# A decoder layer's expert gathers: from 128 tokens and one expert each to four tokens and 32 experts each

## The chip, the cores and the metric

The kernel runs on one core of one Trainium2 chip. The metric is the device time of one execution in microseconds (us), the median of the runs. Engines are named as in the profile: PE is TensorE (PEld its weight loads), DVE is VectorE, ACT is ScalarE, POOL is GpSimd, SP is SyncE.

## The reference

One layer on x of 512 tokens by 1024, all float32. After a norm, one projection feeds a short gated convolution (half of the mixer's channels) and a sparse attention of 8 heads with three branches; both are normed, projected and added to x. Then comes the expert mixer, which takes most of the time:

```python
q = (xt @ wq).reshape(t, 8, 2, 128)
sc = einsum('thcd,hcnd->thcn', q, subkeys)          # 128 keys in each half
sv, si = top_k(sc, 16)                              # per half
best, bi = top_k(sv[..., 0, :, None] + sv[..., 1, None, :], 16)
eidx = i1 * 128 + i2                                # 8 heads x 16 = 128 experts a token
gate = softmax(best)
h = einsum('td,tkd->tk', xc, u[ec]);  a = gc * gelu(h)
out = einsum('tk,tkd->td', a, v[ec])                # u, v: 16384 rows of 1024
```

The sum is added to the residual stream and a last norm gives the output.

## The kernel before

The tokens are worked in four tiles of 128. The **front** of a tile is its attention, the output projection, the second norm, the queries and the choice of experts (`keys`, `cand`, `place`, `gates` for each of the 8 heads, on DVE; together "top-k" here). The projections of all tokens, the convolution and the front of tile 0 run first, with no gather. From then on the **gathers** run: tile t's 128 gathers, one for each of a token's 128 experts, with the front of tile t+1 spread between them.

**A gather** is one indirect DMA that POOL issues (line 572). Partition p is token p, and gets the 8 KB row (u beside v) of its k-th expert, so a gather moves 1 MB. `ring` has 8 slots (`RING`), so a gather may be issued when the one eight before it has been used. There are 512 of them.

**Four gathers make a group** (`GRP`), and two groups fill the ring. DVE takes the dot product of u with the token's own x for each of the four (`group`, line 1376; the dot also reads out an accumulator), then five small steps on [128 x 4] values for the gelu and the gate (lines 1379 to 1387), the third of which ACT follows with a tanh (line 737). ACT builds three diagonal matrices from the results (line 742), PE multiplies the v halves of three gathers by them into `acc` in PSUM (line 1020), and DVE adds the fourth into `xh` itself (line 1392). In short:

```python
# DVE, group(i, q), lines 1373 to 1393
for j in range(GRP):
    dve.wait_ge(landed[s], 16 * i + 16)
    v.tensor_tensor_reduce(ring[:, s, 0:D], ring[:, s, 0:D], xt, ...)
... five small steps ...
v.scalar_tensor_tensor(xh[:, t % 2, :], ring[:, q * GRP + GPE, D:2 * D], pa[:, q, GPE:GPE + 1], xh[:, t % 2, :], ...)
# PE, group(i, q), lines 1017 to 1024
for j in range(GPE):
    pe.wait_ge(diag_ready, 2 * GPE * i + GPE * q + j + 1)
    for half in range(2):
        ins = nc.tensor.matmul(acc[:, half, :], diag[:, j, :], ring[:, q * GRP + j, D + half * 512:D + (half + 1) * 512], ...)
    ins.then_inc(combined, 1)
# POOL, lines 567 to 571: slot j of a group is free after combined (j < 3) or vcombined (j = 3)
```

A float32 matmul with 512 columns shows as two MATMUL rows in the trace; they are called **passes** here. So a group has 12 passes on PE, and a slot of the first three is free after four more of them.

**The order** of the work is written out by tables: `front_plan` and `schedule` put each step of a front in a gap between two groups, on PE, ACT and DVE alike, and `run_plan` (line 1445) walks them, so that each engine does a group and then the steps of its gap. SP loads the weights of the queries (`wq`, 512 KB a half head) through `stream` with 7 slots, 43 loads.

Of the kernel before, what the change touches and what calls it, by code (L numbers as in the profile page):

```python
# [30 lines left out]
P = 128  # L31
# [20 lines left out]
GPE = 3  # L52
ITERS = KTOT // RING
SLOTS = 4
WQ_SLOTS = 7
KEYS = 5
# [13 lines left out]

GAPS = 2 * ITERS - 1
START = 20
# [8 lines left out]
def half_at(t, i):  # L81

    return i if t % 2 == 0 else 1 - i

# [26 lines left out]
def first_topk(n):  # L111


    h = n // 3
    return (19 + n // 2 if h == 0 else START + (n - 3) // 2 if h == 1 else
            START + 3 + (n - 6) * 15 // 17)


def later_topk(n):

    half = 3 * PH // 2
    return GAPS - half + n if n < half else GAPS + (n - half) * 3 // 2


def front_plan(cmp=0, topk=later_topk):
# [3 lines left out]

    plan = [{"pe": [], "act": [], "dve": []} for _ in range(2 * GAPS)]  # L130

    def put(gap, engine, *step):
        plan[gap][engine].append(step)

# [31 lines left out]
    put(14, "pe", "ya", 1)  # L166
    put(15, "dve", "norm2")
    put(15, "pe", "x2_turn")
    put(16, "act", "x2_turned")
    put(16, "dve", "x2_scale")  # L170
    step = 1 if topk is first_topk else 2
    for h in range(PH):
        put(17 + step * h, "act", "pq_out", h)
        put(17 + step * h, "pe", "ps", h)
        put(18 + step * h, "act", "ps_out", h)
    for h in range(PH):
        put(16 + step * h, "pe", "pq", h)
    for n in range(3 * PH):
        gap, h = topk(n), n // 3
        put(gap, "dve", ("keys", "cand", "place")[n % 3], h)  # L180
        if n % 3 == 1:
            put(gap, "act", "best_exp", h)
        if n % 3 == 2:
            put(gap, "dve", "gates", h)
# [21 lines left out]
def schedule():  # L206


    plan, first = front_plan(), front_plan(4, first_topk)
    conv_plan(first)  # L210
    engines = ("pe", "act", "dve")
    done = [("place", 0), ("gates", 0)]
    ahead = [{e: [(0, s) for s in gap[e]] for e in engines} for gap in first[:START]]
    ahead.append({"pe": [], "act": [], "dve": [(0, s) for s in done]})
    inside = [[{e: [] for e in engines} for _ in range(GAPS)] for _ in range(TILES)]
    for t in range(TILES):
        for gap in range(GAPS):
            for e in engines:
                own = first[START + gap] if t == 0 else plan[GAPS + gap]
                inside[t][gap][e] += [(t, s) for s in own[e] if t or s not in done]  # L220
                if t < TILES - 1:
                    inside[t][gap][e] += [(t + 1, s) for s in plan[gap][e]]
    for t in range(1, TILES):
        inside[t][1]["dve"].append((t - 1, ("final_norm",)))
    return ahead, inside
# [5 lines left out]
def wide_order():  # L231

    names = ["kc", "vc", "ks", "kw", "q0", "q1", "q2", "q3", "va", "vb", "gt", "hidk", "hidv", "kcc", "vcc"]
    for gap in AHEAD + [gap for tile in INSIDE for gap in tile]:
        for t, step in gap["pe"]:
            if step[0] == "cmp_scores":
                names += [("sc", t, 0), ("sc", t, 1)]
            elif step[0] == "cmp_values":
                names += [("oc", t)]
            elif step[0] in ("scores", "yc", "ya", "pq", "ps"):  # L240
                names += [(step[0], t, step[1])]
    return {name: n for n, name in enumerate(names)}


def turn_order():

    names = ["gt", "hid"]
    for gap in AHEAD + [gap for tile in INSIDE for gap in tile]:
        for t, step in gap["pe"]:
# [6 lines left out]
            elif step[0] == "x2_turn":  # L256
                names += [("x2", t, 0), ("x2", t, 1)]
# [3 lines left out]
def layer(nc, A, out):  # L261
    WIDE, TURN, wq = wide_order(), turn_order(), wq_plan()
    with ExitStack() as ctx:
# [1284 lines left out]
```

## Time and profile before

| | |
|---|---|
| time, median of 3 runs | 1744.66 us (1742.77 to 1745.06) |
| span of the profiled execution | 1737.0 us; what lies around it, against the median: 7.7 us |
| busy: PE, DVE, ACT, POOL | 1281.5, 1343.8, 300.9, 633.6 us |
| gathers: packets' bytes | 536.9 MB of 590.5 MB |
| mean granted clock of PE | 0.866 of 2.4 GHz |

The time of the profiled execution itself is its span, and the 7.7 us around it are the median's distance from it; they are taken as unchanged. Busy time is a sum over the engine's instructions. The granted clock has two levels, 2.4 and 1.2 GHz, and its mean over a stretch is between 1 and 0.5. A row of a timeline has a start, a duration, engine, line and operation, and in brackets the idle time before it and what ended it.

### The profile page before, as it was taken

What the parts mean: (1) busy time and instruction counts of PE and PEld (TensorE: products, weight loads), DVE (VectorE), ACT (ScalarE), POOL (GpSimd) and SP (SyncE); (2) the same over time, 40 slices, a digit from 0 to 9 for tenths busy, and PEclk for the clock granted to TensorE, in tenths of its full rate; (3) what the DMA queues carried; (4) which work ended last, traced back from release to release, by engine and by line L of the source; (5) the groups of instructions that cost most, each with busy time, mean ns of one, the idle gap of its engine ahead of it and who ended that gap; (6) DMA issues with size and microseconds to landing.
All of it is one profiled execution on the core that took longest, in us unless ns stands there. A gap on an engine that the chain in (4) does not pass through costs nothing.

```text
span 1737.0 us, 14724 instructions
## 1 busy us (share of the span) xinstructions
PE 1281.5 (74%) x4284; PEld 706.3 (41%) x4284; DVE 1343.8 (77%) x3433; ACT 300.9 (17%) x922; POOL 633.6 (36%) x534
## 2 busy tenths in 40 slices
PE   6999868777876767887767677887777656666666
PEld 5878634333443433443334333443444322222222
DVE  4235678999888888999788789988788787786666
ACT  4224111210111111221111112311111111111110
POOL 0000033443433434443443434444434344444442
PEclk9999979879888888998888879988888888888887
DMA  6350698989899999998999999889999899999996
GB/s 248 99 182 25 224 382 341 386 320 345 334 386 390 372 361 381 367 363 329 409 397 390 375 350 388 335 344 357 400 377 381 359 379 386 381 379 372 373 377 252
DMA packets 88554, 590.53 MB, mean 340 GB/s; under 512 B 10400, under 2 KB 11040, under 8 KB 22560
## 3 DMA queue, kind: packets, MB, share of 16 engines
q0 software_dynamic: 73728, 536.90, 78.5%
q1 hardware_dynamic: 14752, 52.76, 8.2%
q8 instruction: 32, 0.52, 0.1%
q14 instruction: 42, 0.34, 0.1%
HBM read 586.48 MB, written 2.10 MB: 339 GB/s over the span
## 4 chain that ended last, share of the span: by engine, by line
PE 33%; DVE 28%; DMA 27%; POOL 6%; issue 4%; ACT 2%; SPq 0%; DVEq 0%; ACTq 0%; POOLq 0%
DMA ring<-uv_dram,idx 27%; PE acc L1020 20%; DVE ring L1376 12%; POOL ring L572 6%; PE acc L806 4%; PE wide L806 3%; DVE xh L1392 2%; PE wide L979 2%; ACT diag L742 1%; ACT pth L737 1%; DVE nmax L1210 1%; PE wide L999 1%; PE wide L855 1%; DVE pt L1381 1%; DVE si L1227 1%
## 5 line engine op out<-in xcount | busy, mean ns | idle before, releaser
L1020 PE MATMUL acc<-ring,diag 128*128 128x512 f32 x1536 | 853.0, 715 | 412.6 <-ACT diag L742 412.5
L572 POOL DMA_INDIRECT ring<-uv_dram,idx x512 | 626.1, 1223 | 906.0 <-PE acc L1020 809.5
L1376 DVE CUSTOM_DVE_ANT_0 ring<-ring,xn 128x1024 f32<-128x1024 f32 x508 | 603.7, 1222 | 176.2 <-DMA ring<-uv_dram,idx 173.7
L1020 PEld LDWEIGHTS acc<-ring,diag 128*128 128x128 f32 x1536 | 342.8, 231 | 874.5 <-issue 437.3
L737 ACT ACTIVATE pth<-pt 128x4 f32<-128x4 f32 x127 | 26.1, 205 | 1049.0 <-DVE pt L1383 1049.0
L1392 DVE SCALAR_TENSOR_TENSOR xh<-ring,pa,xh 128x1024 f32<-128x1024 f32 x127 | 163.1, 1285 | 4.5
L742 ACT ACTIVATE diag<-ident,pa 128x128 f32<-128x128 f32 x381 | 125.3, 392 | 58.0 <-DVE pa L1387 58.0
L999 PEld LDWEIGHTS wide<-probs,stream 128*128 128x128 f32 x1024 | 118.8, 192 | 11.5 <-issue 11.5
L999 PE MATMUL wide<-probs,stream 128*128 128x128 f32 x1024 | 119.5, 275 | 0.0
L1093 DVE TENSOR_TENSOR w_lo<-stream,w_hi 128x1024 fp32r<-128x1024 f32 x22 | 26.8, 1222 | 44.5 <-ACT w_hi L602 44.4
L1385 DVE SCALAR_TENSOR_TENSOR pt<-pth,ph 128x4 f32<-128x4 f32 x127 | 20.6, 162 | 34.5 <-ACT pth L737 34.5
L917 PEld LDWEIGHTS att_ps<-vtok,probsT 128*128 128x128 f32 x320 | 40.6, 192 | 12.4 <-issue 11.0
L682 ACT ACTIVATE probs<-wide,nmax 128x128 f32<-128x128 f32 (+3 forms) x64 | 33.8, 528 | 50.6 <-DVE nmax L1210 48.8
L556 POOL COPY ring<-ring 128x512 f32<-128x512 f32 x1 | 0.6, 613 | 114.6 <-ACT ring L650 114.6
L1376 DVE DVE_READ_ACCUMULATOR2_ANT ph<- 128x1 f32 x508 | 41.1, 81 | 0.0
L917 PE MATMUL att_ps<-vtok,probsT 128*128 128x64 f32 x320 | 39.3, 270 | 0.3 <-ACT probsT L691 0.3
L806 PE MATMUL acc<-xn_hi,w_hi 128*128 128x512 f32 x96 | 38.6, 402 | 0.0
L806 PE MATMUL acc<-xn_hi,w_lo 128*128 128x512 f32 x96 | 37.5, 391 | 0.0
L806 PE MATMUL acc<-xn_lo,w_hi 128*128 128x512 f32 x96 | 37.5, 390 | 0.0
L1227 DVE FIND_INDEX8 si<-sv,keys_s 128x8 uint32<-128x128 f32 x128 | 34.9, 285 | 0.0
L1210 DVE TENSOR_REDUCE nmax<-wide 128x1 f32<-128x128 f32 (+3 forms) x64 | 31.4, 491 | 2.2
L1223 DVE MAX8 sv<-keys_s 128x8 f32<-128x128 f32 x128 | 30.6, 281 | 2.0 <-ACT keys_s L586 1.9
(206 smaller groups left out, 1129.6 us busy)
## 6 DMA issues: line engine op xcount, KB each, us to landing
stream<-wq_dram SPq DMA_DIRECT2D x43, 512.0 KB, 8.6
stream<-wpack_dram SPq DMA_DIRECT2D x30, 512.0 KB, 4.1
ring<-uv_dram,idx POOLq DMA_INDIRECT x512, 8.7
w_out_sb<-w_out_dram SPq DMA_DIRECT2D x2, 2048.0 KB, 8.1
ring<-x_dram SPq DMA_DIRECT2D x4, 512.0 KB, 6.6
xh<-x_dram SPq DMA_DIRECT2D x4, 512.0 KB, 10.6
out_dram<-xn SPq DMA_DIRECT2D x4, 512.0 KB, 6.3
subk<-subk_dram SPq DMA_DIRECT2D x1, 1024.0 KB, 9.3
```

What stands on the lines that cost most here:

```text
L572: nc.gpsimd.indirect_dma_start(out=ring[:, n % RING, :], out_offset=None, in_=A["uv"], in_offset=bass.IndirectOffsetOnAxis(ap=idx[:, t % 2 ...
L737: nc.scalar.activation(pth[:, q, :], pt3[:], ACT.Tanh, scale=GELU_C).then_inc(tanh_ready, 1)
L742: nc.scalar.activation(diag[:, j, :], ident[:], ACT.Copy, scale=pa[:, q, j:j + 1]).then_inc(diag_ready, 1)
L806: ins = nc.tensor.matmul(banks[:, use % 2, :], w[a][:, c, :], xn[b][:, c, :], start=(c == 0 and (a, b) == parts[0]), stop=(c == DC - 1 and ...
L917: ins = nc.tensor.matmul(att_ps[:, b, h * HD:(h + 1) * HD], probsT[:, n % 2, kb * P:(kb + 1) * P], vtok[:, kb, b, (h // HPG) * HD:(h // HP ...
L979: ins = nc.tensor.matmul(wide[:, use % 2, :], lhs, w_out[:, c + CC * (name == "ya"), i * 512:(i + 1) * 512], start=(c == 0), stop=(c == CC ...
L999: ins = nc.tensor.matmul(wide[:, use % 2, a * P:(a + 1) * P], w[:, c, :], xT2[:, c * P:(c + 1) * P], start=(c == 0 and p == 0), stop=(c == ...
L1020: ins = nc.tensor.matmul(acc[:, half, :], diag[:, j, :], ring[:, q * GRP + j, D + half * 512:D + (half + 1) * 512], start=start and j == 0 ...
L1210: v.tensor_reduce(nmax[:, n:n + 1], wide[:, use % 2, 0:(t + 1) * P], AX_X, ALU.max, negate=True).then_inc(max_ready, 1)
L1227: ins = v.max_index(inds[:, k:k + 8], vals[:, k:k + 8], src)
L1376: v.tensor_tensor_reduce(ring[:, s, 0:D], ring[:, s, 0:D], xt, 1.0, 0.0, ALU.mult, ALU.add, ph[:, q, j:j + 1]).then_inc(h_ready, 1)
L1392: v.scalar_tensor_tensor(xh[:, t % 2, :], ring[:, q * GRP + GPE, D:2 * D], pa[:, q, GPE:GPE + 1], xh[:, t % 2, :], ALU.mult, ALU.add).then ...
```

## The change

A gather now has **experts on the partitions**: four tokens times 32 experts, which are two heads' 16 each. A tile still has 128 gathers of 1 MB, in four passes over the heads (`PASSES`, each of 32 gathers) and again in groups of four. What follows from that:

- The top-k results of two heads ([tokens x 32]) are turned on PE into columns of indices and gates (`q_turn`, `indices_out`), so the first gather of a tile needs two heads instead of one.
- Each partition of a gather needs another token's x. ACT makes a selecting matrix of [128 x 128] for each gather (`pick`), and PE multiplies it with the tile's x, split in a high and a low part (`xcat`, made once a tile by `x2_hi` on ACT and `x2_lo` on DVE), into two PSUM banks (`spread_x`). The dot reads x from there. There are two such pairs of banks, `turn` and `att_ps`.
- The gelu has four small steps: two and the gate's product ahead of the tanh's result, and one behind it (`gelu_end`), which stands behind the next gather's dot. It writes the weights into `zbuf`, mostly zeros.
- The v halves are all added by PE (`values_out`): for each gather two matmuls with 32 columns of `zbuf` as weights, into the 32 partitions of `acc` that belong to gather j of the group. The diagonals and DVE's `xh` add are gone.
- A slot is free after `v_used`, which `values_out` counts in its second half. Only `values_out` frees slots.
- `stream` has 6 slots instead of 7 (46 loads of `wq` instead of 43), `keys_s` 2 instead of 5. The front's steps of a later tile lie in single gaps between gathers (`later_plan`): attention from gap 34 on, one top-k step in every third gap from about gap 88. Tile 0 has 5 heads' queries and 3 heads' top-k ahead of the gathers. The turns and outputs of attention go through `wide`.

The diff, cut to what the prediction speaks of:

```diff
+PASSES = PH // 2
+PER = KTOT // PASSES
+GPP = P // GRP
+NQ = PASSES * GPP
+BLK = 4
+ZG = 3
+SELS = 3
-WQ_SLOTS = 7
-KEYS = 5
+WQ_SLOTS = 6
+KEYS = 2
...
+def later_plan():
...
+    for h in range(PH):
+        put(at + 9 * h, "pe", "pq", h, 0)
+        put(at + 9 * h + 1, "pe", "pq", h, 1)
+        put(at + 9 * h + 2, "act", "pq_out", h)
+        put(at + 9 * h + 2, "pe", "ps", h)
+        put(at + 9 * h + 3, "act", "ps_out", h)
+    for n in range(3 * PH):
+        put_topk(put, n, at + 4 + 3 * n)
+    put(NQ - 2, "act", "x2_hi")
+    put(NQ - 1, "dve", "x2_lo")
...
         @block.gpsimd
...
+                for q in range(NQ):
+                    n = t * NQ + q
+                    r = q // GPP
+                    if q % GPP == 0:
+                        pool.wait_ge(idx_ready, t * PASSES + r + 1)
+                    if n >= RING:
+                        pool.wait_ge(v_used, n - RING + 1)
...
         @block.scalar
...
+                elif name == "x2_hi":
+                    act.wait_ge(x2_scaled, t + 1)
+                    if t:
+                        act.wait_ge(xb_full, t * NQ)
+                    nc.scalar.activation(xcat[0:64, 0, :], xn2[0:64, :], ACT.Copy).then_inc(x2_hi, 1)
+                    nc.scalar.activation(xcat[64:P, 1, :], xn2[64:P, :], ACT.Copy).then_inc(x2_hi, 1)
+                    nc.scalar.activation(xcat[0:64, 1, :], xn2[64:P, :], ACT.Copy).then_inc(x2_hi, 1)
...
         @block.tensor
...
-            def group(i, q, first=False, start=False, stop=False):
+            def values_out(group):
...
+                pe.wait_ge(z_ready, group + 1)
+                for half in range(2):
+                    for j in range(GRP):
+                        n = group * GRP + j
+                        at = 32 * (n % (ZG * GRP)) + 7 - i
+                        ins = nc.tensor.matmul(acc[32 * j:32 * j + 32, half, :], zbuf[:, at:at + 32],
+                                               ring[:, n % RING, D + half * 512:D + (half + 1) * 512], start=first,
+                                               stop=(group % (NQ // GRP) == NQ // GRP - 1), skip_group_check=True)
+                        if half == 1:
+                            ins.then_inc(v_used, 1)
+            def spread_x(n):
...
+                if n >= 2:
+                    pe.wait_ge(dotted, n - 1)
+                pe.wait_ge(sel_ready, n + 1)
+                for half in range(2):
+                    ins = nc.tensor.matmul(xb[n % 2][:, half, :], sel[:, n % SELS, :], xcat[:, j // 2, half * 512:(half + 1) * 512],
+                                           start=True, stop=True)
+                ins.then_inc(xb_full, 1)
+            def gather_work(t, q):
...
+                if n > GRP and n % GRP == 1:
+                    values_out(n // GRP - 1)
+                if n + 2 < TILES * NQ:
+                    spread_x(n + 2)
...
         @block.vector
...
+            def gather_work(t, q):
...
+                dve.wait_ge(landed[s], 16 * (n // RING + 1))
+                dve.wait_ge(xb_full, n + 1)
+                v.tensor_tensor_reduce(ring[:, s, 0:D], ring[:, s, 0:D], xb[n % 2][:, :, :].rearrange("p a d -> p (a d)"),
+                                       1.0, 0.0, ALU.mult, ALU.add, ph[:, group % 2, j:j + 1]).then_inc(dotted, 1)
+                if j == 0 and group:
+                    gelu_end(group - 1)
+                if j == GRP - 1:
+                    gelu(t, q // GPP, q % GPP // GRP, group)
```

**PE, around two groups of tile 3.** L1212 is `spread_x`, L1195 is `values_out` (x7 says that the row stands for seven alike, so there are eight matmuls), L1164 a half head's query. Before, a group stood alone, and the steps of the gap behind it:

```order
L1020 MATMUL acc<-ring,diag 128x512 [waits diag_ready]
L1020 MATMUL acc<-ring,diag 128x512
L1020 MATMUL acc<-ring,diag 128x512 [waits diag_ready]
L1020 MATMUL acc<-ring,diag 128x512
L1020 MATMUL acc<-ring,diag 128x512 [waits diag_ready]
L1020 MATMUL acc<-ring,diag 128x512
L999 MATMUL wide<-probs,stream 128x128 [waits streamed5,turn_free0,wide_free1]
L999 MATMUL wide<-probs,stream 128x128 x3
```

And now:

```order
L1212 MATMUL att_ps<-xcat,sel 128x512 [waits sel_ready,dotted]
L1212 MATMUL att_ps<-xcat,sel 128x512
L1212 MATMUL turn<-xcat,sel 128x512 [waits sel_ready,dotted]
L1212 MATMUL turn<-xcat,sel 128x512
L1195 MATMUL acc<-ring 32x512 [waits z_ready]
L1195 MATMUL acc<-ring 32x512 x7
L1212 MATMUL att_ps<-xcat,sel 128x512 [waits sel_ready,dotted]
L1212 MATMUL att_ps<-xcat,sel 128x512
```

The work of a group now stands behind the spread for a gather of the next group, which waits for a dot of that group.

**DVE, around the end of a group of tile 3.** L1601 is the dot (with the row that reads its accumulator), L1612 to L1614 are `gelu`, L1625 is `gelu_end`. Before, a group's end (L1379 to L1387 the small steps, L1392 the fourth gather's add) stood ahead of the next group's first dot:

```order
L1379 TENSOR_TENSOR pt<-ph 128x4 [waits h_ready]
L1381 TENSOR_SCALAR pt<-pt 128x4 [waits gelu_step]
L1383 TENSOR_TENSOR pt<-pt,ph 128x4 [waits gelu_step]
L1385 SCALAR_TENSOR_TENSOR pt<-pth,ph 128x4 [waits tanh_ready]
L1387 TENSOR_TENSOR pa<-pt,gate 128x4 [waits gelu_step]
L1392 SCALAR_TENSOR_TENSOR xh<-ring,pa,xh 128x1024 [waits vcombined,gelu_step]
```

And now:

```order
L1601 ISA ring,ph<-ring,att_ps 128x1024 [waits xb_full,landed3]
L1601 ISA ph 128x1
L1612 SCALAR_TENSOR_TENSOR pt<-ph 128x4 [waits dotted]
L1613 SCALAR_TENSOR_TENSOR pt<-pt,ph 128x4 [waits vorder]
L1614 TENSOR_TENSOR pg<-ph,gm 128x16
L1601 ISA ring,ph<-ring,turn 128x1024 [waits xb_full,landed4,vorder]
L1601 ISA ph 128x1
L1625 SCALAR_TENSOR_TENSOR ring<-pt,pg 128x16 [waits v_used,tanh_ready]
```

The step that `values_out` waits for comes after the dot of the gather in slot 4, so after that gather has landed.

## Rows read from the trace of the kernel before

**Rows 1.** The page: busy time, then granted clock and DMA share in 40 slices.
```profile
PE 1281.5 (74%) x4284; PEld 706.3 (41%) x4284; DVE 1343.8 (77%) x3433; ACT 300.9 (17%) x922; POOL 633.6 (36%) x534
...
PEclk9999979879888888998888879988888888888887
DMA  6350698989899999998999999889999899999996
```

**Rows 2.** Windows: busy us of each engine (x instructions), granted clock, DMA share, GB/s.
```profile
213.00:545.00 332.00, 243.61 (x861) 134.52 (x860) 281.86 (x787) 55.11 (x194) 133.31 (x109) 0.84 0.92 359
545.00:1545.00 1000.00, 726.04 (x2246) 372.73 (x2245) 836.54 (x2159) 160.62 (x526) 420.05 (x343) 0.86 0.94 372
1560.00:1720.00 160.00, 102.45 (x173) 40.77 (x172) 101.84 (x206) 16.69 (x56) 66.00 (x56) 0.80 0.96 377
```

**Rows 3.** Waits over the span: total, times, longest.
```profile
POOL ring L572 <- PE acc L1020: 809.5, 318, 13.6
```

**Rows 4.** Timeline near 1600 us: third and fourth dot, PE's group, next issue.
```profile
1597.95 1.23 DVE L1376 CUSTOM_DVE_ANT_0 ring<-ring,xn 128x1024 f32<-128x1024 f32 x1 [1.26 <-DMA ring<-uv_dram,idx]
...
1600.45 1.22 DVE L1376 CUSTOM_DVE_ANT_0 ring<-ring,xn 128x1024 f32<-128x1024 f32 x1 [1.26 <-DMA ring<-uv_dram,idx]
...
1603.61 7.35 PE L1020 MATMUL acc<-ring,diag 128*128 128x512 f32 x12 [6.60 <-ACT diag L742]
...
1607.67 0.93 POOL L572 DMA_INDIRECT ring<-uv_dram,idx  x1 [7.68 <-PE acc L1020]
```

**Rows 5.** Timeline near 1590 us: the group ahead of that one.
```profile
1585.87 1.76 POOL L572 DMA_INDIRECT ring<-uv_dram,idx  x1 [6.88 <-PE acc L1020]
...
1591.60 5.42 PE L1020 MATMUL acc<-ring,diag 128*128 128x512 f32 x12 [2.02 <-ACT diag L742]
...
1592.31 1.23 DVE L1376 CUSTOM_DVE_ANT_0 ring<-ring,xn 128x1024 f32<-128x1024 f32 x1
...
1593.85 0.94 POOL L572 DMA_INDIRECT ring<-uv_dram,idx  x1 [0.69 <-PE acc L1020]
```

**Rows 6.** Tile ring, 235 to 300 us, then 1560 to 1710 us: issue to landing.
```profile
DMA to landing us min/median/max: 5.3/7.9/11.2
```
```profile
DMA to landing us min/median/max: 6.2/8.8/11.0
```

**Rows 7.** Groups of instructions by form: busy us, mean ns, idle before.
```profile
L1376 DVE CUSTOM_DVE_ANT_0 ring<-ring,xn 128x1024 f32<-128x1024 f32 x508 | 603.7, 1222 | 176.2 <-DMA ring<-uv_dram,idx 173.7
L1392 DVE SCALAR_TENSOR_TENSOR xh<-ring,pa,xh 128x1024 f32<-128x1024 f32 x127 | 163.1, 1285 | 4.5
L1376 DVE DVE_READ_ACCUMULATOR2_ANT ph<- 128x1 f32 x508 | 41.1, 81 | 0.0
L602 ACT ACTIVATE w_hi<-stream 128x1024 fp32r<-128x1024 f32 x22 | 22.9, 1052 | 5.6 <-PE wide L840 5.5
L1385 DVE SCALAR_TENSOR_TENSOR pt<-pth,ph 128x4 f32<-128x4 f32 x127 | 20.6, 162 | 34.5 <-ACT pth L737 34.5
L1344 DVE TENSOR_TENSOR xn<-xh,ln_sb 128x512 f32<-128x512 f32 x8 | 5.6, 699 | 0.3
L1428 DVE TENSOR_TENSOR xh<-xh,acc 128x512 f32<-128x512 f32 x8 | 5.1, 683 | 17.9 <-PE acc L1020 17.9
```

**Rows 8.** The chain that ended last: 24 split-float matmuls, 512 columns, at 2.4 GHz.
```profile
137.85 5.68 PE acc L806 x24
```

**Rows 9.** PE timeline near 1055 us: two heads' scores.
```profile
1055.53 1.13 PE L906 MATMUL wide<-kT,qT 64*128 64x512 f32 x4
```

**Rows 10.** Timelines at the start of the gathers.
```profile
204.49 0.49 DVE L1223 MAX8 sv<-keys_s 128x8 f32<-128x128 f32 x2 [1.93 <-ACT keys_s L586]
```
```profile
213.18 3.74 PE L999 MATMUL wide<-probs,stream 128*128 128x128 f32 x32
213.29 1.14 POOL L572 DMA_INDIRECT ring<-uv_dram,idx  x1 [32.21 <-DVE idx L1260]
...
221.48 1.23 DVE L1376 CUSTOM_DVE_ANT_0 ring<-ring,xn 128x1024 f32<-128x1024 f32 x1 [8.13 <-DMA ring<-uv_dram,idx]
```

**Rows 11.** Timeline of the last gather's dot and of the last sums.
```profile
1722.36 1.23 DVE L1402 CUSTOM_DVE_ANT_0 ring<-ring,xn 128x1024 f32<-128x1024 f32 x1 [0.44 <-DMA ring<-uv_dram,idx]
...
1727.86 1.28 DVE L1428 TENSOR_TENSOR xh<-xh,acc 128x512 f32<-128x512 f32 x2 [1.75 <-PE acc L1020]
```

More of the change, by code:

```diff
@@ L108, in wq_plan, with put_topk, plan_of, first_plan @@
     return plan
-def first_topk(n):
+def put_topk(put, n, gap):
     h = n // 3
[L115 to L130, printed above, removed]
+    put(gap, "dve", ("keys", "cand", "place")[n % 3], h)
+    if n % 3 == 1:
+        put(gap, "act", "best_exp", h)
+    if n % 3 == 2:
+        put(gap, "dve", "gates", h)
+        if h % 2:
+            put(gap + 1, "pe", "q_turn", h // 2)
+            put(gap + 1, "dve", "q_out", h // 2)
+def plan_of(gaps):
+    plan = [{"pe": [], "act": [], "dve": []} for _ in range(gaps)]
     def put(gap, engine, *step):
         plan[gap][engine].append(step)
+    return plan, put
+def first_plan():
+    plan, put = plan_of(START + 1)
+    cmp = 4
     put(cmp, "pe", "cmp_scores")
@@ L176, in front_plan @@
-    for h in range(PH):
-        put(16 + step * h, "pe", "pq", h)
-    for n in range(3 * PH):
[L179 to L184, printed above, removed]
+    put(18, "act", "x2_hi")
+    put(18, "dve", "x2_lo")
+    for h in range(FIRST_PS):
+        put(17 + h, "act", "pq_out", h)
+        put(17 + h, "pe", "ps", h)
+        put(18 + h, "act", "ps_out", h)
@@ L247, in turn_order @@
     names = ["gt", "hid"]
-    for gap in AHEAD + [gap for tile in INSIDE for gap in tile]:
+    for gap in AHEAD:
         for t, step in gap["pe"]:
@@ new lines, in gather_work @@
+            def gather_work(t, q):
+                n = t * NQ + q
+                if n == 0:
+                    for m in range(SELS):
+                        pick(m)
+                if n + SELS < TILES * NQ:
+                    pick(n + SELS)
+                if q % GRP == GRP - 1:
+                    group = (t * NQ + q) // GRP
+                    z = pt[:, group % 2, :]
+                    act.wait_ge(poly_ready, group + 1)
+                    nc.scalar.activation(z, z, ACT.Tanh, scale=GELU_C).then_inc(tanh_ready, 1)
@@ L761, in _ @@
+            run_plan("act", step, gather_work)
         @block.tensor
@@ L1004, in step @@
-                    ins.then_inc(wide_full[use % 2], 1)
+                    if p == 0:
+                        wait_free(pe, wide_free, use)
+                    if i == 0 and p == 0:
+                        for k in range(2):
+                            _, _, free, of = turned_in(("x2", t, k))
+                            wait_read(pe, free, of)
+                    a = half_at(t, p)
+                    _, slot, filled, _ = wq[t, 2 * i + p]
+                    pe.wait_ge(streamed[slot], 16 * filled)
@@ L1026, in edge @@
[L1026 to L1033 removed]
+            def values_out(group):
+                t, i = group // (NQ // GRP), group % (GPP // GRP)
+                first = group % (NQ // GRP) == 0
+                if first and t:
+                    pe.wait_ge(acc_read, 2 * t)
+                pe.wait_ge(z_ready, group + 1)
+                for half in range(2):
+                    for j in range(GRP):
[6 more added lines that the diff above has]
+                            ins.then_inc(v_used, 1)
@@ L1036, in _ @@
+            values_out(TILES * NQ // GRP - 1)
         @block.vector
```

568 lines of the change are left out of this document (319 added, 249 removed).

## The prediction

> **What bounds the kernel now.** I read the page, then windows by stage, the waits, and a timeline of two groups where no front work is left. The page shows no full engine: PE 74%, DVE 77% [rows 1]. The first gather is issued at 213.3 us [rows 10], and the last has landed by 1722.4 us [rows 11], so 511 intervals take 1501 us, 2.94 us each. By stage, an issue every 3.05 us up to 545 us (109 in 332), every 2.92 up to 1545 us (343 in 1000), and 2.86 where only gathers are left (56 in 160) [rows 2]. The DMA share of 0.92 to 0.96 looks like a full queue, but it is not: two neighbouring gathers land 2.50 us apart when work is queued (1597.95 and 1600.45) [rows 4]. So full transfers would need 10.0 us for four, and the last stage takes 11.4.
>
> What is missing is a free slot in time. POOL waits 809 us for PE [rows 3]. From the fourth landing of a group (1600.45) to the next issue (1607.67) go 7.2 us: dot, gelu and diagonals 3.2, then four passes on PE, 4.06 us from 1603.61 [rows 4]. That is at 1.2 GHz, after 6.6 us of idleness; a group after 2.0 us idle runs all its 12 passes in 5.42 us and lets the next issue go after 2.25 [rows 5]. From issue to landing it is 6.2 us at least in this stage, 6.4 in the row at 1585.87, and 5.3 at least early on [rows 5, 6]. I take 6.3. Slow case: 7.2 + 6.3 = 13.5 us. Since the whole next group is under way, this loop spans five gathers: 2.70 us each, and 2.50 is the floor. The measured 2.86 is 0.16 above; the method is a little low.
>
> **The change on that loop.** A slot now becomes free only behind the dot of the *next* group's first gather. The loop starts at that gather's landing and ends at the landing four gathers later, since only three are still under way. Step by step:
>
> - dot and readout: 1.22 + 0.08 = 1.30 us [rows 7]. Its x comes from PSUM. Two products of 512 columns, one with PSUM and one without, take 683 and 699 ns [rows 7], so I add nothing; the bounds are -0.03 and +0.1 us.
> - `gelu_end`, 0.16 us [rows 7], runs beside the spread for the gather two further on, which stands ahead of the group on PE and starts when the same dot ends. The spread is two split-float matmuls: 5.68/24 = 0.24 us each at 2.4 GHz [rows 8], so 0.47, and twice that, 0.95, at 1.2.
> - the four passes of strip j=0, then the issue: 4.06 us at 1.2 GHz, 2.25 at 2.4 [rows 4, 5], if the four strips of 32 columns run beside one another. No row has such strips. The nearest has two heads' scores on two strips of 64 rows: four passes in 1.13 us against 1.8 for four in sequence at the rate of rows 5, and 0.9 for two [rows 5, 9]. So they overlap nearly fully, and I take full overlap; bounds below.
> - issue to landing: 6.3 us.
>
> At 1.2 GHz: 1.30 + 0.95 + 4.06 + 6.3 = 12.6 us for four gathers, 3.15 each. At 2.4 GHz: 1.30 + 0.47 + 2.25 + 6.3 = 10.3 us, 2.58 each. **Which clock?** The group's work shrinks from 12 passes one after another to four deep, and between groups stand spreads of half a microsecond every 2.5 to 3 us. The row at 1603.61 began at the low clock after 6.6 us idle, the one at 1591.60 at the high clock after 2.0 [rows 4, 5]; the stage with only gathers has 0.80, with front work 0.86 [rows 2]. With less PE work in the gaps I expect the low clock at the start of most groups, and take 70% of them: 0.7 x 12.6 + 0.3 x 10.3 = 11.9 us, 2.98 us a gather, 511 x 2.98 = 1523 us.
>
> **Off that path.** DVE loses the fourth gather's add, 1.28 us a group [rows 7], and one small step; it no longer waits 0.27 us for each tanh (34.5 us in 127) [rows 7]: some 1.7 us a group, 220 us in all. That is hidden by the loop above, because DVE idles at its end; where top-k fills the gaps it pays for the steps that no longer come in blocks. ACT gets 512 selections for 384 diagonals, hidden. PE's diagonals go. Three more loads of `wq` are hidden beside waits of POOL.
>
> **Front work that gets in the way.** PE's steps of the gap stand between the spread and the group. Twelve half heads of queries fall there (four for each later tile): 32 passes took 3.74 us [rows 10], so 16 take 1.9, or 3.7 at 1.2 GHz; 12 x 3 = 36 us. Tile 0's first 30 gathers carry a top-k step in every second gap, and a head's top-k is 8.8 us (204.49 to 213.29) [rows 10], so 1.3 + 0.15 + 1.5 + waits, 3.2 us instead of 2.98: 6 us. At three tile borders `x2_lo` waits for the last dot and the next spread for `x2_lo`: 4 us each, 12 us. Sum 54; bounds 20 and 110.
>
> **Start.** Two heads instead of one: +8.8. `x2_hi` puts three ACT copies of 1.05 us [rows 7] ahead of the first keys, and `x2_lo` two products of 1.2 us; 2 of that is idle already [rows 10]: +3.8. The turn of the indices, sixteen small passes and a copy: +1.8. First issue at 227.7 (bounds 222 and 232), first landing 8.2 later [rows 10].
>
> **End.** The last landing to the end was 14.6 us; from the last sums on it is 9.1 as before [rows 11], ahead of it now dot 1.3, gelu and tanh 1.3, passes 3.8: 15.5.
>
> **Sum.** 227.7 + 8.2 + 1523 + 54 + 15.5 = 1828 us of span against 1737.0. With the 7.7 around it: **1836 us**, 5.2% more than the median.
>
> **The rivals.**
>
> *A. The high clock holds, and the gathers run near the queue's own pace (faster).* The loop is then 10.3 us and less than 11.4 decides. For it: DVE, 84% busy from 545 to 1545 us [rows 2], is relieved, and in the attention gaps PE has steps that keep it going. Against it: the sparse pattern of the last stage. 511 x 2.58 = 1318; + 251 for start and end; + 18 and 23 for front work at the high clock; + up to 57 for 46 loads of 0.5 MB at the gathers' pace if nothing hides them; + 7.7: 1618 to 1675, I say 1650 us. Decides: POOL's issues come 2.6 to 2.7 us apart.
>
> *B. The strips do not overlap at all.* Strip j=0 has its fourth pass behind nine others. The run of 12 that began cold took 7.35 us [rows 4], ten of it 6.5. The loop is 1.30 + 0.95 + 6.6 + 6.3 = 15.1 us, 3.78 each: 1932 + 251 + 54 + 8 = 2245 us. Against it: the pair of scores [rows 9].
>
> *C. They overlap in part.* Between full and none, the passes of a strip are stretched. With a stretch of a quarter, the loop grows by 0.9 us: 12.8, 3.2 each, 1948 us. The Trainium skill, "TensorE: Matmul & The Clock Gate", part 3 on packing small matmuls, gives 2.38 times for three column tiles with 512 columns instead of 3, which is this stretch; no run here shows it yet.
>
> *D. It cancels.* DVE's relief in the stages with front work gives what the longer loop takes in the last: 1737 to 1755 us. It needs a loop of 11.3 us throughout.
>
> **How the numbers follow.** The forecast has 0.48; its own range, by the bounds of clock share (40 to 90%), issue to landing (5.8 to 6.5) and front work, is 1750 to 1910. A has 0.26, B 0.10, C 0.10, D 0.06. About 0.2% is what a measurement of this kernel can tell from no change. Faster: A and a third of D, 0.28; same: 0.04; slower: 0.68. For 8 in 10 the range leaves out B and the lower end of A: 1665 to 1960.
>
> **What would show it.** In the profile after: first issue near 228 us; dots still 1.22 us; a group's eight matmuls, 16 passes, in 3.8 us or so at 1.2 GHz, not 7 to 13; POOL idle ahead of each group's first issue and three others 1.2 us apart behind it; DVE waiting for DMA much more than 174 us; a granted clock of 0.7 to 0.8 in the last stage, and POOL's issues 3.0 us apart. Wrong are the forecast and its reason if the clock stays above 0.9, if the slots' release is hidden because landings come 5 us after the issue, or if 16 passes run one behind another.

## The result and the profile after

| | before | changed |
|---|---|---|
| time, median | 1743.7 us | 1894.6 us (1884.6 to 1900.4) |
| ratio | | 1.087, 95% interval 1.083 to 1.091 |
| span of the profiled execution | 1737.0 | 1898.0 |
| busy: PE, DVE, ACT, POOL | 1281.5, 1343.8, 300.9, 633.6 | 1310.8, 1174.5, 373.1, 492.3 |

The change makes the kernel slower by 8.7%. The forecast was 1836 us, 5.2% slower, in a range of 1665 to 1960. The direction and the loop that it named were right, and the time lies inside the range; 59 of the 151 us were missing from the sum, and the runs below say where most of them were.

The page of the changed kernel, busy time, then granted clock and DMA share in 40 slices:

```profile
PE 1310.8 (69%) x6076; PEld 685.8 (36%) x6076; DVE 1174.5 (62%) x3216; ACT 373.1 (20%) x1109; POOL 492.3 (26%) x539
...
PEclk9999876777977677778877777789877787666666
DMA  6332588888889788888988788988989788989896
```

Against [rows 1], DVE lost 169 us of work, and no gain in time shows for it; the queue is less full than before in most slices. The windows by stage, in the columns of rows 2:

```profile
230.00:600.00 370.00, 248.48 (x1167) 125.42 (x1167) 252.88 (x745) 70.34 (x244) 110.78 (x116) 0.76 0.86 334
600.00:1500.00 900.00, 623.50 (x2954) 315.23 (x2958) 599.65 (x1677) 180.31 (x558) 256.70 (x272) 0.77 0.86 337
1560.00:1700.00 140.00, 85.83 (x332) 30.92 (x335) 74.08 (x185) 20.28 (x63) 41.65 (x45) 0.67 0.90 351
```

The share of DMA is 0.86 where it was 0.92 to 0.94 [rows 2], and the granted clock is 0.67 in the stage with only gathers, so PE is at 1.2 GHz for two thirds of that time. The waits say who holds the queue back (total, times, longest):

```profile
POOL ring L697 <- PE acc L1195: 1041.2, 126, 15.5
...
PE turn L1212 <- DVE ph L1601: 359.3, 173, 4.6
DVE ring L1601 <- DMA ring<-uv_dram,idxq: 307.6, 224, 3.9
```

POOL waited 809.5 us in 318 waits [rows 3] and now waits 1041.2 in 126, one for each group behind the second: all four slots of a group come free nearly at once, and late. One turn of the loop in the last stage, from the timelines of DVE, PE and POOL:

```profile
1803.26 1.22 DVE L1601 CUSTOM_DVE_ANT_0 ring<-ring,turn 128x1024 f32<-128x1024 f32 x1 [1.47 <-issue]
1804.41 0.18 DVE L1625 SCALAR_TENSOR_TENSOR ring<-pt,pg 128x16 f32<-128x16 f32 x1
1804.55 1.22 PE L1212 MATMUL turn<-xcat,sel 128*128 128x512 f32 x2 [2.10 <-DVE ph L1601]
1805.70 3.23 PE L1195 MATMUL acc<-ring 128*32 128x512 f32 x16
1806.86 1.22 DVE L1601 CUSTOM_DVE_ANT_0 ring<-ring,att_ps 128x1024 f32<-128x1024 f32 x1 [2.27 <-DMA ring<-uv_dram,idxq]
1809.19 0.94 POOL L697 DMA_INDIRECT ring<-uv_dram,idxq  x1 [6.78 <-PE acc L1195]
...
1815.09 1.22 DVE L1601 CUSTOM_DVE_ANT_0 ring<-ring,turn 128x1024 f32<-128x1024 f32 x1 [1.54 <-issue]
```

Read it as a chain. The first gather of a group has landed, its dot runs from 1803.26 to 1804.48, and the last gelu step of the group before follows at 1804.41. The spread stands ahead of that group's matmuls on PE and takes until 1805.7. The matmuls run 3.23 us, POOL issues at 1809.19, and the dot of that gather, the first of the next group, begins at 1815.09: 11.83 us for four gathers. Over 21 groups of this stage, from the issue at 1604.48 to that at 1856.88, it is 12.02 us:

```profile
1604.48 0.93 POOL L697 DMA_INDIRECT ring<-uv_dram,idxq  x1 [6.76 <-PE acc L1195]
...
1856.88 0.94 POOL L697 DMA_INDIRECT ring<-uv_dram,idxq  x1 [7.14 <-PE acc L1195]
```

The same gathers took 11.23 us for four before, by the same two issues (1460.93 and 1696.82). From here on, "the last stage" is always this stretch of gathers (numbers 420 to 504), and "front stages" the 97 groups ahead of it (32 to 420), in us for four gathers. In the front stages the kernel before took 11.87, the changed one 13.06.

The borders between tiles are worse than either. At the second one:

```profile
1071.84 0.42 DVE L1446 TENSOR_TENSOR cand<-sv 128x256 f32<-128x256 f32 x1
...
1075.07 1.22 DVE L1576 TENSOR_TENSOR xcat<-xn,xcat 64x1024 fp32r<-64x1024 f32 x1
1076.32 1.22 DVE L1577 TENSOR_TENSOR xcat<-xn,xcat 64x1024 fp32r<-64x1024 f32 x1
1077.60 1.22 PE L1212 MATMUL turn<-xcat,sel 128*128 128x512 f32 x2 [9.26 <-DVE xcat L1577]
...
1078.99 1.22 DVE L1601 CUSTOM_DVE_ANT_0 ring<-ring,turn 128x1024 f32<-128x1024 f32 x1 [1.45 <-PE turn L1212]
...
1094.71 1.28 DVE L1644 SCALAR_TENSOR_TENSOR xn<-xh,stat,lnf 128x1024 f32<-128x1024 f32 x1
1095.91 1.21 DVE L1601 CUSTOM_DVE_ANT_0 ring<-ring,turn 128x1024 f32<-128x1024 f32 x1
```

The new tile's first gather had landed at 1073.8, but its x could not be spread: `x2_lo` stands on DVE behind a top-k step of 3.2 us (`cand`, from 1071.84). The dot came 5.1 us after the landing. It is a dot of the loop, and so is the next group's first, which the last norm of the tile before (its last step at 1094.71) delays by 5.1 us again; at the other two borders it is 4.8 to 5.5 us. The three groups from four gathers ahead of a border to eight behind it took 48.1, 49.3 and 48.3 us instead of 36.1.

### The profile page after: what moved, and what is told of

It is laid out like the page before. It is cut to its first block, busy times and chain, and to the rows that moved or that the text cites. A ratio compares the mean times of both kernels' runs of the same rounds, so it can differ in the third digit from the quotient of the medians.

```text
span 1898.0 us, 18888 instructions
## 1 busy us (share of the span) xinstructions
PE 1310.8 (69%) x6076; PEld 685.8 (36%) x6076; DVE 1174.5 (62%) x3216; ACT 373.1 (20%) x1109; POOL 492.3 (26%) x539
## 4 chain that ended last, share of the span: by engine, by line
PE 38%; DMA 29%; issue 15%; DVE 14%; POOL 3%; ACT 0%; SPq 0%; DVEq 0%; POOLq 0%; ACTq 0%
DMA ring<-uv_dram,idxq 28%; PE acc L1195 16%; PE turn L1212 6%; DVE ring L1601 4%; PE acc L949 4%; POOL ring L697 3%; PE wide L1144 3%; PE wide L949 2%; PE wide L1164 2%; PE wide L1063 1%; PE att_ps L1212 1%; PE wide L998 1%; DVE bi L1435 1%; DVE atmp L1463 1%; DVE atmp L1465 1%
## 5 line engine op out<-in xcount | busy, mean ns | idle before, releaser
L697 POOL DMA_INDIRECT ring<-uv_dram,idxq x512 | 483.7, 945 | 1208.6 <-PE acc L1195 1041.2
L1212 PE MATMUL turn<-xcat,sel 128*128 128x512 f32 x512 | 244.0, 567 | 396.0 <-DVE ph L1601 359.3
L1601 DVE CUSTOM_DVE_ANT_0 ring<-ring,turn 128x1024 f32<-128x1024 f32 x256 | 312.2, 1220 | 276.0 <-issue 138.7
L1601 DVE CUSTOM_DVE_ANT_0 ring<-ring,att_ps 128x1024 f32<-128x1024 f32 x256 | 311.8, 1218 | 199.2 <-DMA ring<-uv_dram,idxq 186.4
L1195 PE MATMUL acc<-ring 128*32 128x512 f32 x2048 | 390.4, 903 | 4.3 <-DVE ring L1625 4.3
L1212 PE MATMUL att_ps<-xcat,sel 128*128 128x512 f32 x512 | 225.2, 527 | 150.7 <-DVE ph L1601 150.3
L885 ACT ACTIVATE sel<-block_cols,one_row 128x128 fp32r<-128x128 f32 x512 | 196.7, 395 | 481.6 <-PE att_ps L1212 252.6
L1212 PEld LDWEIGHTS turn<-xcat,sel 128*128 128x128 f32 x512 | 103.3, 246 | 510.3 <-DVE ph L1601 459.3
L1212 PEld LDWEIGHTS att_ps<-xcat,sel 128*128 128x128 f32 x512 | 94.2, 229 | 355.1 <-DVE ph L1601 252.0
L1195 PEld LDWEIGHTS acc<-ring 128*32 128x32 f32 x2048 | 71.0, 147 | 204.2 <-issue 195.5
L1164 PEld LDWEIGHTS wide<-probs,stream 128*128 128x128 f32 x1024 | 141.8, 216 | 7.2 <-issue 1.1
L1164 PE MATMUL wide<-probs,stream 128*128 128x128 f32 x1024 | 141.1, 298 | 0.9 <-ACT probs L844 0.9
L1601 DVE DVE_READ_ACCUMULATOR2_ANT ph<- 128x1 f32 x512 | 42.3, 83 | 0.0
```

The lines of the kernel that those rows point to most:

```text
L697: nc.gpsimd.indirect_dma_start(out=ring[:, n % RING, :], out_offset=None, in_=A["uv"], in_offset=bass.IndirectOffsetOnAxis(ap=idxq[:, r, q ...
L885: nc.scalar.activation(sel[:, n % SELS, :], block_cols[:, :, :].rearrange("p b k -> p (b k)"), ACT.Copy, scale=one_row[:, j % 2, i:i + 1]) ...
L1164: ins = nc.tensor.matmul(wide[:, use % 2, a * P:(a + 1) * P], w[:, c, :], xT2[:, c * P:(c + 1) * P], start=(c == 0 and p == 0), stop=(c == ...
L1195: ins = nc.tensor.matmul(acc[32 * j:32 * j + 32, half, :], zbuf[:, at:at + 32], ring[:, n % RING, D + half * 512:D + (half + 1) * 512], st ...
L1212: ins = nc.tensor.matmul(xb[n % 2][:, half, :], sel[:, n % SELS, :], xcat[:, j // 2, half * 512:(half + 1) * 512], start=True, stop=True)
L1601: v.tensor_tensor_reduce(ring[:, s, 0:D], ring[:, s, 0:D], xb[n % 2][:, :, :].rearrange("p a d -> p (a d)"), 1.0, 0.0, ALU.mult, ALU.add, ...
```

## The experiments

All are edits of the changed kernel, timed against the kernel before on the same chip. The medians are of 4 or 10 runs, of e6 and e12 of 2.

| run | ratio (95%) | median us | front stages | last stage |
|---|---|---|---|---|
| changed kernel | 1.087 (1.083 to 1.091) | 1894.6 | 13.06 | 12.02 |
| e1_both_ahead | 0.9997 (0.997 to 1.002) | 1743.5 | 11.96 | 10.63 |
| e2_gelu_ahead | 1.086 (1.082 to 1.091) | 1895.3 | 13.04 | 11.92 |
| e3_values_ahead | 1.056 (1.051 to 1.061) | 1845.5 | 12.75 | 11.64 |
| e4_spread_x3 | 1.067 (1.063 to 1.072) | 1863.4 | 12.79 | 11.62 |
| e5_both_ahead_warm | 1.017 (1.010 to 1.024) | 1770.3 | 12.19 | 9.97 |
| e6_strip_by_strip | 1.087 (1.079 to 1.095) | 1893.8 | 12.98 | 12.10 |
| e7_group_before_gap | 1.085 (1.078 to 1.092) | 1887.7 | 12.96 | 11.96 |
| e8_no_query_loads | 1.072 (1.069 to 1.075) | 1873.9 | 12.82 | 12.01 |
| e9_topk_at_quiet_gaps | 1.071 (1.067 to 1.076) | 1873.6 | 12.87 | 11.92 |
| e10_both_ahead_quiet | 1.002 (0.999 to 1.005) | 1748.9 | 11.88 | 10.73 |
| e11_quiet_and_late_warm | 0.995 (0.992 to 0.998) | 1735.0 | 11.93 | 10.13 |
| e12_ring_of_seven | 1.318 (1.311 to 1.325) | 2298.4 | 16.16 | 15.27 |

### Is it the loop through the slots?

**e1_both_ahead** puts both halves of the order back:

```diff
-                if n > GRP and n % GRP == 1:
+                if n and n % GRP == 0:
                     values_out(n // GRP - 1)
...
-                if j == 0 and group:
-                    gelu_end(group - 1)
                 if j == GRP - 1:
                     gelu(t, q // GPP, q % GPP // GRP, group)
+                    gelu_end(group)
```

> The last gelu step is put back ahead of the next dot, and the group's eight matmuls ahead of the spread that waits for that dot. Theory L (the loop through the slots spans four landings, because a slot becomes free only behind the next group's first dot): now it spans five. Dot 1.2, gelu with tanh 1.1, matmuls to the issue 3.65, issue to landing 5.7, lateness 0.4: 12.1 us for five, 2.4 each, which is under the transfers' own 2.47. So 10.0 to 10.8 us for four in the last stage instead of 12.3, POOL idle ahead of a group's first issue only some 3 us, and 1640 to 1720 us, ratio 0.94 to 0.99. Theory K (the low clock of PE and the front's steps are what costs, the place of the step is not): 1850 to 1890 us. Theory Q (gathers with experts on partitions move slower by themselves): above 1800 us.

The whole 8.7% is gone, and the time is the kernel's before to within 0.3%. The forecast for this run, 1640 to 1720 us, was missed: the last stage, 10.63, is in the stated 10.0 to 10.8, but the front stages still take 11.96. One turn of its timeline, around the fourth dot of a group:

```profile
1608.76 1.22 DVE L1601 CUSTOM_DVE_ANT_0 ring<-ring,att_ps 128x1024 f32<-128x1024 f32 x1 [1.27 <-DMA ring<-uv_dram,idxq]
...
1610.71 0.19 DVE L1624 SCALAR_TENSOR_TENSOR ring<-pt,pg 128x16 f32<-128x16 f32 x1 [0.24 <-DVE pg L1613]
...
1611.20 3.04 PE L1195 MATMUL acc<-ring 128*32 128x512 f32 x16
1611.25 1.22 DVE L1601 CUSTOM_DVE_ANT_0 ring<-ring,turn 128x1024 f32<-128x1024 f32 x1 [0.35 <-DMA ring<-uv_dram,idxq]
...
1614.50 0.93 POOL L697 DMA_INDIRECT ring<-uv_dram,idxq  x1 [7.72 <-PE acc L1195]
```

The matmuls begin 1.2 us after the fourth dot's end, as the next gather lands, and no spread stands between. The wait for the tanh costs DVE 0.24 us, and DVE has that to spare.

**e2_gelu_ahead** is the second half of that diff alone.

> Only the DVE half of the change undone: the last gelu step ahead of the next dot, PE's order as it was. Theory L: no gain, since on PE the group still stands behind the spread, and the spread still waits for that dot; 12.2 us for four in the last stage, ratio 1.08 to 1.09. A theory in which the wait for the last gelu step itself holds PE: a gain, ratio below 1.05.

**e3_values_ahead** is the first half alone.

> Only the PE half: the group's matmuls ahead of the spread and of the steps of the gap, the last gelu step behind the next dot as it was. Theory L: the loop still spans four landings, but loses the spread, 1.1 us at the low clock, and the steps of the gap: 11.2 us for four in the last stage and some 11.6 with front work, 1700 to 1790 us, ratio 0.98 to 1.03. If the place of the last gelu step does not matter: as the run with both, below 0.98.

The DVE half alone does nothing (1895.3 against 1894.6), since PE's order still ties the matmuls to the same dot. The PE half alone gains 3%, less than expected: 11.64 in the last stage, not 11.2, and 1845.5 us, not 1700 to 1790. From the dot's end to the matmuls 1.05 us are spared, but 0.55 of them come back between issue and landing (6.27 instead of 5.72, means over the stage). The two together gain 8%. So the named step costs by its partner: either of the two places keeps the loop at four landings, and only both at once let it span five. The PE half also takes the front steps of the gap out from ahead of the matmuls; e7 below does that alone and gains 0.10 us in the front stages, so it is not what e1 gains by.

**e12_ring_of_seven** goes the other way, with one slot fewer (the unused one stays in memory, so nothing else moves).

```diff
-RING = 8
+RING = 7
```

> The change as it is, with 7 slots in use instead of 8. Theory L by its own numbers: the gather that waits for the release by a group's matmuls is now the fourth behind, not the eighth slot: gather 4g+7 instead of 4g+8. It lands 12.0 us after gather 4g+4, and 4g+8, the next group's first, lands one interval later, 3.3 to 3.6 us where the queue has run dry. So 15.3 to 15.6 us for four in the last stage instead of 12.0, some 16 with front work, 127.75 x 15.8 = 2018 us and 251 around it: 2220 to 2320 us, ratio 1.27 to 1.33. If something else than the slots sets the pace (PE's sequence of waits, DVE, the queue): under 2000 us.

The last stage takes 15.27 us for four and the kernel 2298 us. The issues of two neighbouring groups stand 15.2 us apart, with 10.5 to 10.9 us of waiting ahead of each four:

```profile
2092.30 0.94 POOL L698 DMA_INDIRECT ring<-uv_dram,idxq  x1 [10.87 <-PE acc L1196]
2093.55 0.94 POOL L698 DMA_INDIRECT ring<-uv_dram,idxq  x1 [0.30 <-issue]
2094.79 0.94 POOL L698 DMA_INDIRECT ring<-uv_dram,idxq  x1 [0.30 <-issue]
2096.03 0.94 POOL L698 DMA_INDIRECT ring<-uv_dram,idxq  x1 [0.30 <-issue]
2107.50 0.94 POOL L698 DMA_INDIRECT ring<-uv_dram,idxq  x1 [10.54 <-PE acc L1196]
```

One slot is worth 3.2 us a group here, and nothing else was changed. With e1 on one side and this on the other, the loop through the slots is shown to set the pace of the changed kernel.

### What PE's clock is worth

**e4_spread_x3** adds work: the spreads that do not stand ahead of a group's matmuls are multiplied three times.

```diff
-                for half in range(2):
+                for half in [0, 1] * (1 if n % GRP == 2 else 3):
```

> Work added on PE: each spread is multiplied three times into the same banks, except the one that stands ahead of a group's matmuls, so the loop is not longer by itself. Theory K, and the part of theory L that goes by the clock: PE stays at 2.4 GHz nearly throughout (granted clock above 0.9), spread 0.5 to 0.7 and matmuls to the issue 2.2 us instead of 3.65: 10.4 us for four in the last stage, 1700 to 1780 us, ratio 0.97 to 1.02, faster by added work alone. If the clock does not rise: slower, 1900 to 1990 us.

PE multiplies 2.5 times as many spreads, and the kernel is faster by 31 us. A timeline of its last stage:

```profile
1645.65 0.73 PE L1212 MATMUL turn<-xcat,sel 128*128 128x512 f32 x2 [2.53 <-DVE ph L1601]
1646.32 1.92 PE L1195 MATMUL acc<-ring 128*32 128x512 f32 x16
...
1648.49 0.94 POOL L697 DMA_INDIRECT ring<-uv_dram,idxq  x1 [5.26 <-PE acc L1195]
...
1652.56 1.22 DVE L1601 CUSTOM_DVE_ANT_0 ring<-ring,att_ps 128x1024 f32<-128x1024 f32 x1 [1.23 <-DMA ring<-uv_dram,idxq]
...
1656.50 1.22 DVE L1601 CUSTOM_DVE_ANT_0 ring<-ring,turn 128x1024 f32<-128x1024 f32 x1 [2.23 <-issue]
```

At the high clock the matmuls take 1.92 us instead of 3.23. But the expected 10.4 us did not come: it is 11.62, and the kernel's time is not 1700 to 1780 us. The new gather was issued 1.8 us sooner after the dot and lands 7.9 us later instead of 5.8, because the group's fourth gather, whose dot begins at 1652.56, is still being moved.

The granted clock was 0.94 over the last stage, but only 12 of its 21 groups multiplied in 1.92 us; the other nine took 2.9 to 3.3. After the 12 the new gather landed 7.4 us after its issue in the mean, after the nine 5.75, and the next group's first dot came 10.8 to 12.3 us later in the first case and 11.2 to 11.9 in the second. So what the high clock gave to one group went into waiting in the queue; of 1.35 us gained up to the issue over all 21 groups, 0.96 came back there.

**e5_both_ahead_warm** does both: the order of e1, and spreads multiplied 4, 1, 2 and 3 times.

```diff
+                for half in [0, 1] * ((4, 1, 2, 3)[n % GRP]):
```

> The order of e1_both_ahead, and spreads multiplied 4, 1, 2 and 3 times (the one ahead of a group's matmuls once), to keep PE at 2.4 GHz. In the first run of this order the last stage took 10.96 us for four with DMA at 0.99 of its time, the stages with front work some 12. If there the low clock is what makes matmuls, spreads and front steps late (theory K for what is left): granted clock above 0.9, 10.2 us in the last stage, 11.3 in the others, 1640 to 1700 us, ratio 0.94 to 0.975. If DVE's steps and the DMA queue set those stages: within 1% of 1743 us.

The last stage is better than expected and the whole is worse, 1.5% slower than e1. A window in its last stage shows the floor of this kernel, with clock 1.00 and a queue that is full:

```profile
1600.00:1720.00 120.00, 90.34 (x432) 45.98 (x430) 65.84 (x143) 19.25 (x60) 44.30 (x48) 1.00 1.01 418
```

48 gathers in 120 us, 2.50 each. The front stages got worse, 12.19 against 11.96, although their clock rose from 0.81 to 0.94: the gathers' dots began 2.6 us after their landing there, in e1 1.5 (means over the first gathers of the groups). A likely reason, argued from the order and not tested: DVE's front steps wait for PE's front steps of the same gap, and those now stand behind up to eight spread matmuls.

**e11_quiet_and_late_warm** was built on that: repeats only in the last 91 gathers, and e10's placement (below).

> As e10_both_ahead_quiet, with the repeated spreads of e5_both_ahead_warm only in the last 91 gathers, where no front work runs. There e5 took 10.06 us for four and e1 10.71: 22 x 0.65 = 14 us less than e10_both_ahead_quiet, 1688 to 1712 us, and the clock's part of e5 shown apart from the harm that its repeats did to front steps. If the repeats do nothing by themselves: as e10_both_ahead_quiet within 0.3%.

Its last stage falls from e10's 10.73 to 10.13, 12.6 us over those 21 groups, and its time by 13.9 us. At 1735 us it is 0.5% faster than the kernel before, above the expected 1688 to 1712 because e10 was too.

### How the four strips overlap

**e6_strip_by_strip** changes only the order in which a group's eight matmuls are issued.

```diff
-                for half in range(2):
-                    for j in range(GRP):
+                for j in range(GRP):
+                    for half in range(2):
                         n = group * GRP + j
```

> The change as it is, but a group's eight matmuls go strip by strip (both halves of a strip in a row) instead of in turn over the four strips. If strips overlap because neighbouring matmuls go to different ones (16 passes in the time of four: 3.3 to 3.6 us), they now overlap only where one strip follows another: about 13 passes in sequence, 5.6 us at 2.4 GHz and 11 at the low clock; the first slot comes free as early as before, the fourth 7 us later, and the time is 1950 to 2150 us. If the order of issue does not matter, within 1% of 1895 us.

The order does not matter at all: 1893.8 us, and the same 3.4 to 3.7 us for 16 passes in its timeline of PE:

```profile
1821.30 1.22 PE L1212 MATMUL turn<-xcat,sel 128*128 128x512 f32 x2 [3.90 <-DVE ph L1601]
1822.45 3.38 PE L1195 MATMUL acc<-ring 128*32 128x512 f32 x16
1825.76 0.74 PE L1212 MATMUL att_ps<-xcat,sel 128*128 128x512 f32 x2
...
1833.05 1.22 PE L1212 MATMUL turn<-xcat,sel 128*128 128x512 f32 x2 [2.18 <-DVE ph L1601]
1834.20 3.66 PE L1195 MATMUL acc<-ring 128*32 128x512 f32 x16
```

### What the front's steps cost

**e7_group_before_gap** moves the group's matmuls ahead of the front steps of that gap, and nothing else.

```diff
-                if n > GRP and n % GRP == 1:
-                    values_out(n // GRP - 1)
                 if n + 2 < TILES * NQ:
                     spread_x(n + 2)
+                if n and n % GRP == 0:
+                    values_out(n // GRP - 1)
```

> The change as it is, with a group's matmuls still behind the spread and still behind the last gelu step, but ahead of the front's steps of that gap instead of behind them. Theory L with front steps in the loop: dot to matmuls 1.3 us in all stages instead of 1.8 to 2.0; the last stage stays at 12.2 us for four, the others fall from 13.1 to 12.5: 1840 to 1875 us, ratio 1.055 to 1.075. If front work costs by DVE's lateness or DMA traffic alone: within 0.5% of 1895 us.

From the dot's end to the matmuls the mean fell from 1.79 to 1.12 us in the front stages, as meant. The total fell by only 0.10: the dots began 0.33 us later, probably since DVE's steps now waited for PE's front steps behind the matmuls, and issue to landing grew by 0.23. The forecasts of 12.5 and of 1840 to 1875 us were wrong, and with 1.078 to 1.092 for the ratio its time cannot be told from that of the changed kernel.

**e8_no_query_loads** shrinks 30 loads of 0.5 MB that fall between gathers. What it leaves out is most of the weights of the later tiles' queries, which are computed from old ones.

```diff
+                    few = D if t == 0 else 8
-                    sp.dma_start(stream[:, slot, :], A["wq"][what]).then_inc(streamed[slot], 16)
+                    sp.dma_start(stream[:, slot, 0:few], A["wq"][what][:, 0:few]).then_inc(streamed[slot], 16)
```

> The change as it is, but the loads of wq for the tiles behind the first move 8 columns instead of 1024 (what is left out: those tiles' queries are computed from old weights). 30 loads of 0.5 MB fall between gathers. If front work costs by traffic: 30 x 1.25 us at the gathers' pace, 37 us less: 1850 to 1865 us, ratio 1.06 to 1.07. If it costs by the lateness of DVE's dots and of PE's group (theory L with front steps in the loop): below 10 us, within 0.5% of 1895 us.

It gains 20.7 us, between the two expectations: the loads are not hidden, and cost 0.7 us each instead of the 1.25 that their size makes at the gathers' pace. Issue to landing fell from 6.09 to 5.83 us in the front stages, and nothing moved in the last.

**e9_topk_at_quiet_gaps** and **e10_both_ahead_quiet** move the queries and the choice of experts of later tiles to other gaps, the one with the changed order, the other with that of e1.

```diff
-        put(at + 9 * h, "pe", "pq", h, 0)
+        put(at + 1 + 8 * h, "pe", "pq", h, 0)
...
-        put_topk(put, n, at + 4 + 3 * n)
+        put_topk(put, n, at + 8 * (n // 3) + (4, 5, 8)[n % 3])
```

(e10 has no offset of 1 in the first and (7, 8, 11) in the second.)

> The change as it is, but the queries and the choice of experts of a later tile are put at those gaps of a group that do not stand in the loop: DVE's steps behind the first or second dot of a group (gaps 0 and 1 of 4) instead of every third gap, PE's queries at gaps 1 to 3, never at gap 0, behind which the group's matmuls stand. If front work costs because its steps fall into the loop: dot late by 0.2 instead of 0.6 us, dot to matmuls 1.3 instead of 2.0 in that stage, half of the 110 us of front work is attention's and stays, 20 to 45 us less: 1850 to 1875 us, ratio 1.06 to 1.075. If it costs wherever it stands: within 0.5% of 1895 us.

> The order of e1_both_ahead, with queries and choice of experts at the gaps that are quiet there (DVE's steps behind the fourth or first dot of a group, PE's at gaps 0 to 2). If lateness of the steps is what keeps e1 at 12.0 us for four where front work runs, against 10.7 in its last stage: 11.4 in the stages of queries and choice, 20 to 40 us less than 1743: 1700 to 1725 us, ratio 0.975 to 0.99. If that work costs wherever it stands: within 0.5% of 1743 us.

e9 gains 21 us, at the edge of what was expected. e10 gains nothing: 1748.9 against 1743.5, not 1700 to 1725. Its first dots of a group even begin 2.4 us after their landing in the front stages, in e1 1.5. So this placement does not help a loop of five landings; whether another would is not shown. What decides the front stages there was not settled; the DMA share is 0.92 in the stretch from 880 to 1020 us, so it is not the queue alone.

## Why the prediction was right, and where its sum was short

- **The loop.** Right: four landings instead of five, shown from both sides by e1 and e12. It was put at 12.6 us at the low clock and 10.3 at the high one, 11.9 by a mix; the last stage measured 12.02. That it came so close is luck, as errors cancel. The low clock was put at 70% of the groups, but none of the 21 multiplied in 1.92 us: they took 2.8 to 3.6 us, 3.4 in the mean (granted clock 0.66 over the stage, and 0.50 to 0.67 during these matmuls). That made the spread 1.21 us where the mix had 0.81, and matmuls to issue 3.74 where it had 3.5. Issue to landing was put at 6.3 us and was 5.72, as only the group's fourth gather is still under way at the issue. The terms as measured are 0.12 from the landing to the dot, 1.22 for it, 1.21 to the matmuls, 3.74 to the issue, 5.72 to the landing. The sign "a granted clock of 0.7 to 0.8" was missed by a little.
- **The strips.** Full overlap was right: 16 passes in 1.92 us at 2.4 GHz against 1.81 for four in sequence [rows 5], a stretch of 0.06. Rival C had a stretch of a quarter. The Trainium skill, "TensorE: Matmul & The Clock Gate", part 3 on packing small matmuls, has 2.38 times for three column tiles of 512 columns; the trace has 3.8 times (4 x 1.81 / 1.92) for four tiles of this shape (float32, 128 rows, 32 columns of weights), so it disagrees here.
- **Rival A** did not come: the high clock does not hold by itself. Nor does e4 support its 10.3 us: where the matmuls ran at the high clock there, the next group's first dot came 10.8 to 12.3 us behind the one before, 11.7 in the mean. The forecast of A kept 6.3 us from issue to landing also for an earlier issue, and there it was 7.4.
- **Start and end.** First issue 230.9 us, put at 227.7 (bounds 222 and 232). First landing 5.8 us later, not 8.2 as before [rows 10]; why it was longer there was not looked into. End 14.8, put at 15.5.
- **The failed term: front work.** It was put at 54 us, bounds 20 and 110, and came out twice as large. What is left behind 236.7 us to the first landing, 127.75 x 12.02 = 1535.6 us, and the 14.8 of the end is 110.9 us. The borders take (48.1 + 49.3 + 48.3) - 3 x 36.1 = 37.4 of it, where 12 was said: the conversion was priced, but not that it stands behind a top-k step on DVE, nor that the last norm of the tile before makes the next group's first dot late as well. Traffic takes some 21 by e8, where the prediction gave loads no term in its sum and called three of them hidden beside waits of POOL; they are not hidden from a transfer that the loop waits for. Some 6 of these 21 fall at the borders too (e8's take 45.5, 47.3 and 46.6 us). That leaves 53 to 59 for queries, choice of experts and attention, where 42 was said for the first two and nothing for the third. How they divide stays open: e9 moved steps out of the loop and got back 21 us, and e7's 7 us are within the spread of the runs. The reading of the borders is from the trace; no run moved `x2_lo` or the norm.
- **DVE's relief** of 220 us a kernel (169 measured on the page) shows no gain, as said for the stage with only gathers: DVE now waits 308 us for landings. What it gave in the front stages no run separates.

The sum was made of 227.7 + 8.2 + 1523 + 54 + 15.5; it measured 230.9 + 5.8 + 1535.6 + 110.9 + 14.8 = 1898.0 us. The 7.7 us around the span were not a fixed cost: the profiled execution took 1738.7 us for a span of 1737.0 before and 1899.7 for 1898.0 now, 1.7 more both times. The rest is where it lies among the runs, 6.0 below the median before and 5.1 above it now, so the spans differ by 161 us and the medians by 151.

With the order of e1, putting experts on partitions is as fast as the kernel before, not faster: it wins 0.6 us a group in the last stage and loses 17.5 us at the start and some at the borders (41.9 to 43.5 us for three groups, where the kernel before takes 37.5 to 38.4).

## What to carry to other kernels

Where a ring of buffers feeds transfers, count in units of landings how far it is from the landing that triggers a release to the landing that the release allows; moving a step behind "the next one" takes a whole landing out of the loop, here 8% of the time, even when the step takes 0.2 us and the engines have time. Look for the partner: when two engines' orders both tie the release to the same event, undoing one of them leaves the loop as it is (here it gave nothing and 3%, both together 8%). And price a queue as either empty or busy: an earlier issue was worth its full time only as far as the transfers ahead of it had landed.

## What was not expected of the hardware

- Four strips of 32 columns run side by side whatever order their matmuls are issued in: 16 passes in 1.92 us at 2.4 GHz and 3.64 at 1.2, and 1.94 and 3.66 with each strip's four passes issued in a row (e6).
- Added work made the kernel faster: 2.5 times the spreads raised the granted clock of the last stage from 0.66 to 0.94 and took 31 us off the kernel, while a group's matmuls fell from 3.4 to 2.5 us in the mean (1.92 where the clock was high throughout).
- In the changed kernel a gather issued when all before it had landed took 5.4 to 6.0 us from issue to landing (15 cases), and the next one landed 3.1 to 4.9 us behind it; the third and fourth of a group mostly followed 2.5 us apart.
